# A hybrid S5 and sparse-attention decoder layer on eight cores: order of the first products, on-chip moves in place of transfers, and buffers freed earlier

## The edit

- **U by landing.** The products of U for windows 0 and 1 are taken in the order in which weight tiles land, with both windows' share of a tile together; window 2's tokens are fetched ahead of the fourth U tile, window 3's behind it; the low part of the fourth tile is made by GpSimd in place of VectorE; ScalarE takes window 1's block ahead of the third and fourth tiles.
- **Compression input.** ScalarE writes `Xc` from PSUM, with four copies for each tile in place of one to `kvcT`; the eight transfers go.
- **Own stream rows.** TensorE turns `hown` back with eight products by the identity and ScalarE copies them to `hres`; the transfers of x and of the norm's rows, and the second norm, go.
- **Output matrix.** One transfer makes the first odd row, and ten GpSimd copies make the other rows by even shifts; six transfers go.
- **Compressed values.** They are multiplied once per two pairs of heads, beside another product on the other half of the array.
- **Slots.** Offset 140 and offsets 144 and 148 become slots behind k's last tile; 112 comes free later and 116 no longer at that place.

```diff
--- before.py
+++ after.py
@@ -92,14 +92,15 @@
     (0, used("v", 3), FIRST_SLOTS[8:10]),
     (STATES_BUILT, EVERY, O_SLOTS[1:]),
     (STATES_BUILT, used("xo", 7), O_SLOTS[:1]),
+    (used("k", 3), used("gmn", 7), (140,)),
+    (used("k", 3), used("w1", 3), (144, 148)),
     (STATES_IN, EVERY, (197.25,)),
     (STATES_IN, used("gmn", 7), (88, 92)),
     *((used("v", b), EVERY, (48 + 4 * b, 64 + 4 * b)) for b in range(4)),
     (used("v", 3), EVERY, (40, 44)),
     (used("gmn", 3), EVERY, S5_SLOTS),
     (used("w1", 0), EVERY, (28,)),
-    (used("w1", 0), used("xq", 7), (112,)),
-    (used("w1", 0), used("gmn", 7), (116,)),
+    (used("w1", 7), used("xq", 7), (112,)),
     (used("w2", 0), EVERY, (120, 124)),
     (used("gmn", 7), EVERY, (36,)),
     (BLOCKS_SCORED, used("xo", 7), (148,)),
@@ -153,7 +154,7 @@
 PHASE = (0, 2, 1, 3)
 H0_BANKS = ((0, 1), (6, 7))
 WHI_OF = (0, 1, 2, 3, 4, 5, *(c % 2 for c in range(6, 16)))
-LN_BANKS = (1, 1, 5, 2)
+LN_BANKS = (None, 1, 5, 2)
 SCORE_BANKS, TURN_BANKS, PV_BANKS = (1, 5, 0), (2, 3, 7), (6, 4)
 
 NSA_OUT, WO_OUT, XQ_OUT, XV_OUT, XO_OUT, FOUT_OUT = (0, 5), (6, 4), (0, 5), (0, 5), (1, 2), (0, 1)
@@ -207,7 +208,7 @@
     rinv, shift0 = at_next("rinv", [P, 4]), at_next("shift0", [P, 4])
     nmax, sums, winv = at_next("nmax", [P, 4]), at_next("sums", [P, UNITS]), at_next("winv", [P, UNITS])
     cmax, wcmp, gates = at_next("cmax", [P, NPAIR]), at_next("wcmp", [P, NPAIR]), at_next("gates", [P, NPAIR, 3])
-    lst, lmv, lvar, lsd = (at_next("lst", [P, 6]), at_next("lmv", [P, 2]), at_next("lvar", [P, 1]), at_next("lsd", [P, 1]))
+    lmv, lvar, lsd = (at_next("lmv", [P, 2]), at_next("lvar", [P, 1]), at_next("lsd", [P, 1]))
     eps = at_next("eps", [P, 1])
     xmax, xsum, xinv = at_next("xmax", [P, 2]), at_next("xsum", [P, 2]), at_next("xinv", [P, 2])
     done1, warm, warmed = at_next("done1", [P, 1]), at_next("warm", [P, 1]), at_next("warmed", [P, 1])
@@ -225,7 +226,7 @@
     Pw = at("Pw", [P, 2, NGP, CH, GC], 136)
     Otmp = at("Otmp", [P, NGP, CH, GC], 96)
     Ost = at("Ost", [P, NGP, 2, CH, GC], 152)
-    Hown = at("Hown", [P, NGP, 2, 32], 112)
+    Hown = at("Hown", [P, NGP, 2, 32], 136)
     Mst = at("Mst", [P, CH, NG, GC], 168)
     m7T = at("m7T", [P, 4, P], 34)
     U1 = at("U1", [P, NG, 4, GC], 96)
@@ -241,13 +242,12 @@
     yT = at("yT", [P, 4, OWN], 190)
 
 
-    kvcT = at("kvcT", [P, 4, T], 112)
     kT = at("kT", [P, 4, T], 120)
     VA = at("VA", [P, 4, 512], 16)
     qP = at("qP", [P, HALF], 28)
     qHi, qLo = (at(n, [P, NPAIR, P], o, F32R) for n, o in (("qHi", 152), ("qLo", 96)))
     kS = at("kS", [P, 4, 2, T], 168, F32R)
-    Xc = [at(f"Xc{o}", [P, 2, NKV, 8, 32], at_) for o, at_ in enumerate((136, 80))]
+    Xc = [at(f"Xc{o}", [P, 2, NKV, 8, 32], at_) for o, at_ in enumerate((112, 80))]
     hidK = at("hidK", [P, 2, NKV, 32], 146)
     hidV = at("hidV", [P, 2, NKV, 4, 32], 147)
     kcS = at("kcS", [P, NKV, 32], 151, F32R)
@@ -264,7 +264,6 @@
     gate_nsa = at("gate_nsa", [P, HALF], 34)
     mixed = at("mixed", [P, HALF], 116)
     nsa_part = at("nsa_part", [P, HALF], 118)
-    norm_rows = at("norm_rows", [P, 2, HALF], 104)
     late_rows, row_sel = at("late_rows", [44, HALF], 80), at("row_sel", [44, 6 * P], 82)
     rows_hi_lo, sel_r = at("rows_hi_lo", [44, HALF], 85, F32R), at("sel_r", [44, 6 * P], 104, F32R)
     hres = at("hres", [P, HALF], 144)
@@ -298,10 +297,10 @@
         w_used, w_hi_ready, w_lo_first, w_lo_ready = sem("w_used"), sem("w_hi_ready"), sem("w_lo_first"), sem("w_lo_ready")
         x_landed = [sem(f"x_landed{a}") for a in range(4)]
         ident_landed, ctab_landed, ptab_landed = sem("ident_landed"), sem("ctab_landed"), sem("ptab_landed")
-        rows_landed, mem_landed = [sem(f"rows_landed{n}") for n in range(2)], sem("mem_landed")
+        rows_landed, mem_landed = sem("rows_landed"), sem("mem_landed")
         mem_turned, memT_ready = sem("mem_turned"), sem("memT_ready")
         rows_ready, rows_spread = sem("rows_ready"), sem("rows_spread")
-        m_moved, xc_landed, out_stored = sem("m_moved"), sem("xc_landed"), sem("out_stored")
+        m_moved, out_stored = sem("m_moved"), sem("out_stored")
 
         dve_step = sem("dve_step")
         x_normed_act, x_normed_dve = sem("x_normed_act"), sem("x_normed_dve")
@@ -348,21 +347,20 @@
 
         @block.sync
         def _(sp_):
-            def output_rows():
+            def odd_rows():
 
                 sp_.wait_ge(m_zero, 1)
                 sp_.wait_ge(m7_ready, 1)
-                for j in range(CH - 1):
-                    sp_.dma_start(Mst[0:GC * (j + 1), j, :, :], Mst[GC * (7 - j):P, 7, :, :]).then_inc(m_moved, 16)
+                sp_.dma_start(Mst[0:P - GC, 6, :, :], Mst[GC:P, 7, :, :]).then_inc(m_moved, 16)
 
             for c, (name, i, cols) in enumerate(TILES):
                 r = SLOT_OF[c]
-                for a in {0: (0,), 1: (1,), 4: (2, 3)}.get(c, ()):
+                for a in {0: (0,), 1: (1,), 3: (2,), 4: (3,)}.get(c, ()):
                     sp_.dma_start(xtok[:, a, :], I["xw"][a]).then_inc(x_landed[a], 16)
                 if c == 0:
                     sp_.dma_start(ctab[:, 0:FIRST_COLS], I["ctab"][:, 0:FIRST_COLS]).then_inc(ident_landed, 16)
                 if c == FREED_BY.index(used("v", 0)):
-                    output_rows()
+                    odd_rows()
                 if c == 6:
                     sp_.dma_start(ptab[:, :], I["ptab"]).then_inc(ptab_landed, 16)
                     sp_.dma_start(ctab[:, FIRST_COLS:], I["ctab"][:, FIRST_COLS:]).then_inc(ctab_landed, 16)
@@ -437,14 +435,14 @@
             window_deviation(1)
             split(1)
             window_norm(1)
+            stream_block(1)
             split(2)
             split(3)
-            stream_block(1)
             window_deviation(2)
             window_norm(2)
             window_deviation(3)
+            stream_block(2)
             window_norm(3)
-            stream_block(2)
             split(4)
             stream_block(3)
             split(5)
@@ -462,8 +460,12 @@
             for t in range(4):
                 split(t + 6)
                 act.wait_ge(w_used, used("kvc", t))
-                copy(kvcT[:, t, :].rearrange("p (b q n) -> p b q n", b=4, q=4),
-                     bank[t % 2][:, :].rearrange("p (b n q) -> p b q n", b=4, q=4)).then_inc(kvc_ready, 1)
+                for e in range(2):
+                    for odd in range(2):
+                        last = copy(Xc[0][64 * odd:64 * odd + 64, t // 2, 2 * (t % 2) + e, :, :].rearrange("p (b q) n -> p b q n", b=2),
+                                    bank[t % 2][64 * e:64 * e + 64, 256 * odd:256 * odd + 256].rearrange(
+                                        "p (b n q) -> p b q n", b=2, q=4))
+                last.then_inc(kvc_ready, 1)
                 if t >= 1:
                     for j in ((), (0,), (1, 2), (3,))[t]:
                         act.wait_ge(s5_turned, UT_TURNED + j + 1)
@@ -490,17 +492,8 @@
                 act.wait_ge(s_done, j + 1)
                 copy(H[:, j // 2, 8 * (j % 2):8 * (j % 2) + 8, 1:NCH + 1], bank[2 + j][:, :].rearrange(
                     "p (g n) -> p g n", g=8)).then_inc(h_loaded, 1)
-            act.wait_ge(kvc_ready, 4)
-            act.wait_ge(wst_ready, 8)
-            for zz in range(2):
-                for e in range(2):
-                    src = kvcT[64 * e:64 * e + 64, 2 * zz:2 * zz + 2, :]
-                    dst = Xc[0][:, zz, e:NKV:2, :, :].rearrange("p h i n -> p h (i n)")
-                    for odd in range(2):
-                        act.dma_start(dst[64 * odd:64 * odd + 64], src[:, :, 256 * odd:256 * odd + 256]).then_inc(xc_landed, 16)
             split(14)
             split(15)
-            act.wait_ge(xc_landed, 8 * 16)
             for a in range(4):
                 act.wait_ge(w_used, used("v", 3))
                 copy(VA[:, a, :], bank[2 + a][:, :]).then_inc(v_ready, 1)
@@ -538,6 +531,8 @@
                 "p (j q n) -> p j q n", j=CH, q=4), ACT.Gelu_apprx_tanh).then_inc(g_ready, 1)
             act.wait_ge(mix_gates_ready, 1)
             act.activation(gate_ssm[:, :], gate_ssm[:, :], ACT.Sigmoid).then_inc(mix_gates_ready, 1)
+            act.wait_ge(h0_turned, 9)
+            copy(hres[:, :], bank[4][:, :]).then_inc(hres_ready, 2)
             act.wait_ge(w_used, used("gn", 0))
             act.activation(gates[:, :, :], bank[7][:, 0:3 * NPAIR].rearrange("p (m b) -> p m b", b=3), ACT.Sigmoid).then_inc(
                 gates_ready, 1)
@@ -548,9 +543,6 @@
             act.wait_ge(tc_ready, 1)
             act.activation(Tc[:, :, :], Tc[:, :, :], ACT.Exp).then_inc(pc_ready, 1)
 
-            act.dma_start(hres[:, :], I["xp"]).then_inc(rows_landed[0], 16)
-            act.wait_ge(y_done, 2)
-            act.dma_start(norm_rows[:, :, :], I["lnrows"]).then_inc(rows_landed[0], 16)
             def row_exp(u):
                 act.wait_ge(max_done, u + 1)
```

(146 more changed lines are left out.)

## The program it belongs to

```python
h = layer_norm(x, ln_emb_g, ln_emb_b)                     # x: 512 x 1024
u, q, kv_c, kv_s, kv_w, g_nsa, g_mix = split(h @ w_in)    # w_in: 1024 x 5168
y_ssm = s5_branch(u, ...)                                 # 32 groups of 16 channels, 64 complex states each
y_nsa = nsa_branch(q, kv_c, kv_s, kv_w, g_nsa, ...)       # compressed + selected + window, gated per head
mixed = (sigmoid(g_ssm) * y_ssm + sigmoid(g_nsa) * y_nsa) @ w_out
h = layer_norm(ALPHA * h + mixed, ln1)
h = layer_norm(ALPHA * h + cross_attention(h, mem), ln2)
h = layer_norm(ALPHA * h + (silu(h @ w_gate) * (h @ w_up)) @ ffn_w_out, ln3)   # d_ff = 2816
```

## Where the time went without the edit

| What | Value |
|---|---|
| Measured time, median of 3 (range) | 349.0 us (348.01 to 369.71) |
| The profiled execution's own time | 350.14 us |
| Its span, slowest core (core 1) | 348.3 us |
| Spans of the eight cores | 342.6 to 348.3 us |
| Granted TensorE clock, mean by core | 0.989 to 0.998 |
| TensorE busy | 332.2 us (95%) |
| VectorE, ScalarE, GpSimd busy | 172.8, 121.6, 25.6 us |
| Moved by DMA | 96.53 MB, mean 277 GB/s |
| Read from HBM | 93.93 MB |

### One profiled run, no edit

One profiled execution on the slowest core, in us unless ns is written; L12 is line 12 of the kernel. 1 busy time (PEld: TensorE's weight loads), 2 busy tenths in 40 slices (PEclk: granted clock), 3 DMA queues, 4 the chain that ended last, 5 costly groups with the idle time before them and its releaser, 6 DMA issues.

```text
span 348.3 us, 5689 instructions; the slowest of 8 cores (342.6 to 348.3 us)
## 1 busy us (share of the span) xinstructions
PE 332.2 (95%) x2309; PEld 217.8 (63%) x2309; DVE 172.8 (50%) x418; ACT 121.6 (35%) x231; POOL 25.6 (7%) x28
## 2 busy tenths in 40 slices
PE   6699999999999999999999999999999999999973
PEld 3477887665587785998568865745546533345631
DVE  3686699589782999573476733322410400000004
ACT  3657912543144113464378822304122020110200
POOL 3640000000000000000045400000000000000000
PEclk9989999999999999999999999999999999999998
DMA  7995085556874999999999999999999999999960
GB/s 204 309 325 194 9 294 183 181 182 215 235 215 125 283 274 313 322 337 342 342 310 317 342 352 319 330 340 327 339 332 310 323 338 320 329 326 327 344 246 32
DMA packets 28776, 96.53 MB, mean 277 GB/s; under 512 B 3254, under 2 KB 4918, under 8 KB 28622
## 3 DMA queue, kind: packets, MB, share of 16 engines
q1 hardware_dynamic: 26912, 92.93, 82.4%
q10 hardware_dynamic: 1838, 3.24, 3.2%
HBM read 93.93 MB, written 0.26 MB: 270 GB/s over the span
## 4 chain that ended last, share of the span: by engine, by line
PE 74%; DMA 14%; DVE 5%; ACT 3%; ACTq 2%; SPq 1%; issue 1%; POOL 0%
PE bank L1140 67%; DMA slot<-w_fout 5%; DMA Xc<-kvcT 5%; PE bank L1168 4%; DMA slot<-w_u 4%; ACTq L500 2%; PE bank L1302 1%; PE bank L1189 1%; DVE bnst L700 1%; DVE wlo L694 1%; ACT VA L392 1%; PE bank L1291 1%; DVE Tc L694 0%; ACT hF L417 0%; DVE Sr L998 0%
## 5 line engine op out<-in xcount | busy, mean ns | idle before, releaser
L1140 PE MATMUL bank<-slot,aT 128*64 128x256 f32 (+2 forms) x416 | 68.6, 481 | 0.0
L1140 PEld LDWEIGHTS bank<-slot,aT 128*64 128x64 f32 x416 | 28.6, 137 | 33.2 <-issue 26.2
L400 ACT ACTIVATE whi<-slot 128x1024 fp32r<-128x1024 f32 x16 | 16.9, 1056 | 45.4 <-PE bank L1140 41.9
L1140 PE MATMUL bank<-whi,hHi 128*128 128x512 f32 x64 | 22.1, 409 | 4.1 <-ACT whi L400 2.8
L1140 PE MATMUL bank<-hHi,whi 128*128 128x512 f32 x64 | 25.7, 401 | 0.0
L1140 PE MATMUL bank<-hLo,whi 128*128 128x512 f32 x64 | 25.0, 391 | 0.0
L1140 PE MATMUL bank<-hHi,wlo 128*128 128x512 f32 x64 | 24.9, 390 | 0.0
L694 DVE TENSOR_TENSOR wlo<-slot,whi 128x1024 fp32r<-128x1024 f32 x13 | 16.9, 1304 | 14.9 <-ACT whi L400 14.7
L1140 PE MATMUL bank<-slot,hown 128*64 128x512 f32 (+1 forms) x128 | 23.9, 506 | 0.0
L1140 PE MATMUL bank<-slot,sT 128*64 128x256 f32 x176 | 20.9, 383 | 2.7 <-DMA slot<-w_fout 2.7
L681 POOL TENSOR_SCALAR Sr<-Sr,winv,gates 128x512 f32<-128x512 f32 x16 | 12.3, 768 | 152.0 <-DVE winv L1005 151.8
(11 more groups left out here) (260 smaller groups left out, 550.5 us busy)
## 6 DMA issues: line engine op xcount, KB each, us to landing
slot<-w_fin SPq DMA_DIRECT2D x32, 512.0 KB, 18.7
slot<-w_fout SPq DMA_DIRECT2D x22, 512.0 KB, 19.1
slot<-w_finb SPq DMA_DIRECT2D x16, 384.0 KB, 16.6
slot<-w_gms SPq DMA_DIRECT2D x8, 512.0 KB, 13.8
slot<-w_q SPq DMA_DIRECT2D x8, 512.0 KB, 5.5
slot<-w_gmn SPq DMA_DIRECT2D x8, 512.0 KB, 10.6
slot<-w_w SPq DMA_DIRECT2D x8, 512.0 KB, 10.5
slot<-w_nsa SPq DMA_DIRECT2D x8, 512.0 KB, 18.5
```

The costliest lines, as they stand in the source:

```text
L400: act.activation(whi[WHI_OF[c]][:, :], slot[SLOT_OF[tile]][:, :], ACT.Copy).then_inc(w_hi_ready, 1)
L1140: return pe.matmul(o, w, a, start=start, stop=stop)
```

## Expected

TensorE was taken to bound the kernel between the start and the last tiles, so its idle time at both ends counted: 349.0 - 2.5 - 2.7 - 0.6 = 343.2 us, range 339.0 to 347.5.

## Measured

Run time went up by 6.2%.

The changed kernel took 370.64 us (370.27 to 371.13) where the kernel before took 349.52 us: ratio 1.062, 95% interval 1.055 to 1.069. The median of the changed kernel is that of four executions; a fifth took 397.64 us, with cores 4 to 7 at a mean clock of 0.83 and cores 2 and 3 at 0.91 to 0.92.

What follows compares the result with a forecast made beforehand.

Steps and rivals of the forecast that it cites:

- Step 1: Start of the kernel, first U products: window 1's products by tiles 0 and 1 fill TensorE's idle time, 2.5 us off.
- the early gap: TensorE, 10.88 to 17.78 us: 0.90, 0.49 and 2.29 us idle and four products of zeros, to be filled by window 1.
- Step 2: End of the kernel: the slowest core's wait for the SwiGLU block's output tiles counted as gone, 2.7 us off.
- the three slots behind k: Transfers at 104 to 108 us: the added slots let them run in that idle time, up to 4 us more.
- Step 3: Elsewhere: turning rows back adds about 0.9 us; pairing compressed values and dropping the first norm's small products give about that back.
- Step 4: Strongest way to slower: ten GpSimd copies slow VectorE's scan or finish late, S5 output waits some 10 us, 357 us; slower 0.04.
- smaller gaps: End of the kernel, beside the output-tile wait: 0.6 us more taken off.

## Looking back

### Why the prediction was wrong

**Main cause.** Of the 21.1 us between the medians, 349.52 and 370.64 us, all but one or two are TensorE's granted clock and not added work. In the profiled execution of the changed kernel cores 2 and 3 had a granted clock of 0.81 from 30 to 188 us and ended at 366.5 and 368.5 us; the six others, at mean clocks of 0.988 to 0.997, ended at 343.7 to 349.9 us, about where all eight cores of the kernel before ended (342.6 to 348.3 us). The 158 us at 0.81 are enough for it: a product took 0.262 us there from start to start and 0.227 us at full clock, which makes some 21 us by an estimate from these figures, and core 3 ended 21.8 us later than in the kernel before. In each of the five executions of the changed kernel on that chip two to six cores, always in pairs, had a mean clock of 0.92 or less; of four executions of the kernel before, one took 369.71 us. On a chip where the kernel before itself took 366.57 us, the changed one took 369.31; on another they took 355.89 and 355.19 us. So the 6% was seen in one set of executions only, and the instructions do not account for it.

**What is shown and what is open.** That the lower clock makes the time is shown. That the change brought it on is supported, and not settled. In profiled executions with the new order of U's products, pairs of cores or a whole die fell to 0.81 between 21 and 30 us in four of five; with the old order (the kernel before once, the changed kernel with only U's old order put back twice) in none of three. Where it fell, it came back between 25 and 37 us on two chips, and at 188 us in the result. On one of those two chips the new order stood at 369.3 us in the changed kernel and 369.7 us in the kernel before, the old one at 367.2 and 366.6 us: the early fall goes with some 2 to 3 us, not with 21. The long fall of the result was met in no later run, and the kernel before never ran there at the clocks that it had beside the result, so which part of the change tips it, or whether chance or the chip does, stays open. What speaks for the chip: behind 120 us the clock of every core falls again and again on those two chips with either order. A pause of 1.6 to 1.9 us put into U's new order was tried on a chip on which the clock did not fall early without it either, which decides nothing.

The Trainium skill, "TensorE: Matmul & The Clock Gate", section "Seeing it yourself", tells of a peak-current limiter that takes a whole die to 13/16 of the clock, 0.81, and holds it while the load lasts. The value agrees with the rows here. The rest does so only in part: cores 2 and 3 fell at 29 us while 0 and 1 of the same die stayed at 1.00, and the clock rose again at 188 us under a TensorE that was busy all the time.

**Step 1, the new order of the first products gives 2.5 us: failed, it gave nothing and lost 0.75 us on the core followed here.** The prediction filled the early gap with window 1's products, and they did go there. It did not ask what window 2 would then wait for. On a core at full clock the norm of window 2's tokens took 2.67 us in place of 0.54, beside GpSimd's 4.82 us of low parts, and TensorE stood still for 1.70 us; kvc began at 40.35 us in place of 39.60, though 0.23 us of that was already there at the first product. Without that wait it would have begun some 0.95 us earlier than before (an estimate: 39.60 - 40.35 + 1.70), so the 2.5 us was too large as well. One reason is in the reading: the 0.90 us idle lies ahead of the stretch that it was counted in, and the idle time of 2.29 us is that of core 1, where the core followed here had 1.21 us. Of the five other cores at full clock four began kvc 0.7 to 1.5 us later and one 0.1 us earlier. On another chip, on the die whose clock did not fall early, kvc began at 39.3 to 40.8 us with the new order and at 39.4 to 40.5 us with the old, so the loss may be of these two executions; no trace shows a gain of 2.5 us. The Trainium skill, "SBUF — State Buffer", section "Who interferes with whom", says that VectorE in a two-port mode and GpSimd exclude each other for a whole instruction; the 2.67 us agrees with that, as the norm ended at 23.89 us, 0.28 us behind GpSimd's low parts.

**Step 2, the wait at the end goes, 2.7 us: failed, 0.6 went.** The bytes were right (96.53 to 93.99 MB, some 7.7 us at 330 GB/s), and they were off the path, as was said. But it was wrong that fewer bytes would end the wait for the SwiGLU block's output tiles: on core 1, 2.7 us became 2.1. Nor did the three slots behind k fill the idle stretch at 104 to 108 us: the DMA share of core 1 is 0.00 there in both traces. The queue got ahead earlier, filled every slot, and stood at a DMA share of 0.66 and 0.29 in 190 to 210 us, where it had been 1.0. Behind that, the slots bound the lead, and from 220 to 330 us the transfers ran at 333 GB/s where they had run at 330.

**Step 3, other small terms: about right.** On the core at full clock, the eight products that turn the core's own rows back moved what follows by 0.87 us (0.9 was said), and the value products, without the first norm, gave back 1.05.

**Step 4, GpSimd's row copies as the strongest way to slower: the mechanism is there, at 1.5 of the 10 us.** The prediction feared that ten copies on GpSimd would slow VectorE's scan and hold up the S5 output by 10 us. Beside the copies the first scan groups took 6.27 us in place of 4.44 and two later ones 2.78 in place of 1.39; the S5 output began 2.27 us later, of which 1.5 came behind the start. It is no part of the 21 us.

**The sum at full clock.** 0.75 for U, 1.5 for v and the S5 output, 0.87 for the rows, and 1.05 back at the scores come to +2.1 us on core 5 (342.6 to 344.7 us), with nothing left for the 0.6 us of smaller gaps, where the prediction had -5.8 for the slowest core. The five others at full clock moved by +0.7, +1.3, +2.4, +1.6 and -0.1 us. The 0.21 us that the prediction gives a product counts the products cut by the window's ends; from start to start it is 0.227 us, and nothing in the sum hangs on it.

**The step that cost most is one that was not in the sum.** The prediction took the full clock of one profile as given for the changed kernel, a term put at nothing; two to six cores at a mean clock of 0.92 or less took some 20 us in its place. The times already held an execution of 369.71 us; that was a second price of the same kernel, and needed a rival of its own, with a chance.

### What to carry to other kernels

In a kernel that keeps TensorE of all eight cores busy, compare clocks core by core before reading a difference: the cores left at 1.00 show what the instructions cost, and runs of both kernels on a second chip show whether a gap of that size comes back. Here it did not. Work given to GpSimd had a price on VectorE at the same time, here 2.1 us for one norm and 1.8 us for two groups of scan steps, and such a price counts where TensorE waits next. Bytes taken off a busy queue can be worth little at the end if all buffers fill up in between, here 0.6 us for 2.5 MB; ask first which slot the late tile waits for.

### What was not expected of the hardware

- A granted clock of 0.81 for a pair of cores, and not for their die: in the profiled execution of the changed kernel cores 2 and 3 fell at 29 us and rose at 188 us, while cores 0 and 1 stayed at 1.00.
- The kernel before took 349.5 us beside the result and 363.2, 366.6 and 355.9 us on three chips, with no change in its instructions.
- Behind a pause of 1.81 us in TensorE's work core 0 went to a clock of 0.50 at 22 us, while other cores of the same execution stayed at 1.00.
